# A state-space stage put in another order: sine and cosine tables, turned powers, modulation tiles and one modulation row

### Which function is being tuned?

```python
c_act = silu(c)
ada = einsum('bd,lde->lbe', c_act, ada_w) + ada_b          # modulation: shifts, scales, gates
h = _modulate(_rmsnorm(x, norm_mix_pre[0]), sh_m, sc_m)
# _s5_mixer
u = h @ w_in
delta = exp(log_step); mag = exp(a_re * delta); ang = a_im * delta
lb = mag * (cos(ang) + i sin(ang))
bb = (lb - 1) / a * b                                      # per group of 16 channels, 64 states
state[t] = lb * state[t-1] + bb @ u[t]
y = gelu(re(c @ state) + d_skip * u)
z = y @ w_out
y = z[..., :D] * sigmoid(z[..., D:])
x = x + g_m * _rmsnorm(y, norm_mix_post[0])
h = _modulate(_rmsnorm(x, norm_ffn_pre[0]), sh_f, sc_f)
x = x + g_f * _rmsnorm((silu(h @ gate) * (h @ up)) @ down, norm_ffn_post[0])
```

### Which lines change?

ScalarE takes both table activations ahead of the second input copy (`u_out(1)`), and the fourth spread ahead of the copies of the third power. The fourth power is turned into banks 0 to 3, each as the third power's copy leaves it, in place of banks 4 and 7. TensorE multiplies modulation tiles 4 to 7 at other places, 14 and 15 among the products with w_out; the second batch's row is copied after two gelus in place of before them. The third batch's row, its turn and its columns move from the norm before the feed-forward into the feed-forward's first group.

```diff
--- before.py
+++ after.py
@@ -354,7 +354,7 @@
 
         def power_bank(j, c, h):
 
-            return 2 * c + h if j == 2 else (4, 7)[h]
+            return 2 * c + h if j >= 2 else (4, 7)[h]
 
 
         @block.sync
@@ -518,21 +518,21 @@
             turned_power(1)
             spread_b(2)
             compact(c_small, 2048, "c_loaded")
+            spread_b(3)
             turned_power(2)
-            spread_b(3)
+            act.wait_ge(S("phase"), 1)
+            act.activation(cos_tab, sin_tab, ACT.Abs).then_inc(S("phase_abs"), 1)
+            spread_c(1)
             turned_power(3)
             u_out(0)
-            spread_c(1)
-            act.wait_ge(S("phase"), 1)
-            act.activation(cos_tab, sin_tab, ACT.Abs).then_inc(S("phase_abs"), 1)
-            spread_c(2)
             act.wait_ge(S("phase_abs"), 1)
             act.wait_ge(S("half_pi"), 1)
             act.activation(cos_tab, cos_tab, ACT.Sin, scale=-TWO_PI, bias=half_pi).then_inc(S("table"), 1)
+            spread_c(2)
+            act.activation(sin_tab, sin_tab, ACT.Sin, scale=TWO_PI).then_inc(S("table"), 1)
             spread_c(3)
+            spread_c(4)
             u_out(1)
-            act.activation(sin_tab, sin_tab, ACT.Sin, scale=TWO_PI).then_inc(S("table"), 1)
-            spread_c(4)
             for _ in range(ACT_PAD):
                 act.nop().then_inc(S("act_filler"), 1)
             for h in range(2):
@@ -565,9 +565,9 @@
                     act.activation(w_hi[qn % 4][:, :], tile(n, i * QUARTER, QUARTER), ACT.Copy
                                    ).then_inc(S("w_hi"), 1)
 
-            ada_rows(1, 7)
             gelu(0)
             gelu(1)
+            ada_rows(1, 7)
             act.wait_ge(S("v"), SLABS)
             split(Q_OUT, AT["w_out", 0], 2)
             gelu(2)
@@ -600,7 +600,7 @@
             act.activation(cols(tab_junk, 10), cols(ones, 0), ACT.Sqrt)
             root("mix0p")
             split(Q_FFN, AT["ffn_gu", 0], 4)
-            squares("ffn0", cols(x, 0, D), cols(hsT, 0, D), "residual_pool", 1, then=lambda: ada_rows(2, 7))
+            squares("ffn0", cols(x, 0, D), cols(hsT, 0, D), "residual_pool", 1)
             normed("ffn0")
 
             act.wait_ge(S("gates"), 2)
@@ -656,6 +656,8 @@
                 if blocks_ == 1:
                     part("gu", 0)
                     gated_result(j)
+                else:
+                    ada_rows(2, 7)
                 part("gu", 1)
                 silu(0)
                 part("gu", 2, 0, 2)
@@ -1127,7 +1129,6 @@
             dve.wait_ge(S("gates"), 1)
             residual("mix0p", [cols(zz, b * D, D) for b in range(TB)], psum[:, 2 * BANK:4 * BANK], zz)
             normed("ffn0")
-            ada_cols(2, 6)
             split(Q_FFN, AT["ffn_gu", 0], 2, last=False)
             dve.wait_ge(S("modulation"), 1)
             modulate("ffn0", 8, A_SHF, hT)
@@ -1181,6 +1182,7 @@
                     product(0)
                     item_places(j + 1)
                 else:
+                    ada_cols(2, 6)
                     part("gu", 1)
                     product(0)
                 part("gu", 2, 0, 2)
@@ -1533,8 +1535,7 @@
                         if j < 2 and r >= 2:
                             pe.wait_ge(S("bbT_act"), r - 1)
                         if j == 3:
-                            pe.wait_ge(S("bbT_act"), 10 + c)
-                            pe.wait_ge(S("bbT_dve"), 2 + c)
+                            pe.wait_ge(*((S("bbT_dve"), 1 + c) if h else (S("bbT_act"), 9 + c)))
                         for k in range(4):
                             mm = pe.transpose(bank(power_bank(j, c, h), k * P, P),
                                               cols(wide_b[j], c * 1024 + (4 * h + k) * P, P), ident)
@@ -1627,24 +1628,24 @@
                                                start=False, stop=(b == STRIDE - 1 and c == 1))
                 mm.then_inc(S("y_ssm"), 1)
 
+            project(0)
             turn_power(2)
-            project(0)
+            ada(1, 7, 4)
             project(1)
             turn_power(3)
+            ada(1, 7, 5)
             project(2)
             pe.wait_ge(S("bbT_act"), 12)
             pe.wait_ge(S("bbT_dve"), 4)
-            ada(1, 7, 4)
             v(0)
+            project(3)
             tap_products(0)
-            project(3)
-            ada(1, 7, 5)
+            ada(1, 7, 6)
             tap_products(1)
             v(1)
-            ada(1, 7, 6)
             project(4)
+            ada(1, 7, 7)
             project(5)
-            ada(1, 7, 7)
             v(2)
             ada(1, 7, 8)
             project(6)
@@ -1657,12 +1658,11 @@
             y(0)
             ada(1, 7, 11)
             y(1)
+            y(2)
             pe.wait_ge(S("ada_rows"), 2)
             ada(2, 7, 12)
-            y(2)
-            ada(2, 7, 13, 14)
             y(3)
-            ada(2, 7, 15)
+            ada(2, 7, 13)
             ada_turn(1, 5)
 
             for i in range(4):
@@ -1672,12 +1672,10 @@
                 if i >= 2:
                     pe.wait_ge(S("z_gated"), TB * (i - 1))
                 up_product(Q_OUT + 4 * i, Z_BANKS[i % 2], s_hi, s_lo, T, 0, 0 if i == 0 else None)
-                ada(2, 7, *((), (24,), (25,), (26,))[i])
+                ada(2, 7, *((14,), (15, 24), (25,), (26,))[i])
             pe.wait_ge(S("z_gated"), 4 * TB)
             gates(1, 4)
             ada(2, 7, 27)
-            ada_turn(2, 6)
-            pe.wait_ge(S("ada_cols"), ADA_COLS[2])
             turned("ffn0", xn)
 
             def swiglu(tag, blocks_, groups, x_hi, x_lo, width, h_, h_hi, h_lo, q0, j):
@@ -1710,6 +1708,7 @@
                     pe.wait_ge(S(tag + "_lo"), g + 1 + j * groups)
                     if blocks_ == 2 and g == 0:
                         pe.wait_ge(S("gate_row"), 1)
+                        pe.wait_ge(S("ada_cols"), ADA_COLS[2])
                     for i in range(2):
                         qn = q0 + quarters_before(groups, "dn", g) + i
                         pe.wait_ge(S("w_lo"), qn + 1 + j * E_QUARTERS)
@@ -1724,6 +1723,8 @@
                 if blocks_ == 1:
                     combine(j)
                     turn_places(j)
+                else:
+                    ada_turn(2, 6)
                 up(1)
                 turn(0)
                 if blocks_ == 1:
```

### What does the profiler show before the change?

The page is one execution under the profiler, slowest core; times in us unless marked ns, Lnnn a source line. Parts: engine busy times, 40 slices in busy tenths (PEclk is TensorE's granted clock), DMA queues, the critical chain, the costliest instruction groups (busy, mean ns, idle before and its releaser), DMA issues.

```text
span 1660.5 us, 24320 instructions
## 1 busy us (share of the span) xinstructions
PE 1561.2 (94%) x8374; PEld 1211.6 (73%) x8374; DVE 1250.6 (75%) x1630; ACT 1014.5 (61%) x1278; POOL 65.9 (4%) x36
## 2 busy tenths in 40 slices
PE   4798989999999879999999999999999999999997
PEld 2665767888665468887887887887887887887885
DVE  7673454554433178989989989988998998998997
ACT  4512454443312147877877877877877886876884
POOL 0000010000000010001001001001001001001000
PEclk9888999999998969999999999999999999999999
DMA  9367974534640727987987897887987997897860
GB/s 399 147 230 309 393 306 174 213 136 175 247 167 36 312 88 303 376 346 303 369 363 298 354 376 288 370 360 287 379 351 296 372 375 292 350 376 301 354 253 25
DMA packets 34018, 475.26 MB, mean 286 GB/s; under 512 B 4016, under 2 KB 4144, under 8 KB 4912
## 3 DMA queue, kind: packets, MB, share of 16 engines
q1 hardware_dynamic: 33968, 474.57, 72.0%
HBM read 473.51 MB, written 1.05 MB: 286 GB/s over the span
## 4 chain that ended last, share of the span: by engine, by line
PE 89%; DVE 4%; issue 2%; ACT 2%; DMA 0%; ACTq 0%; DVEq 0%
PE psum L1503 23%; PE psum L1505 23%; PE psum L1504 23%; PE psum L1916 2%; PE psum L1469 2%; PE psum L1704 2%; PE psum L1883 2%; PE psum L1559 1%; PE psum L1754 1%; DVE hT L1421 1%; PE psum L1597 1%; PE psum L1774 1%; PE psum L1938 1%; PE psum L1493 1%; PE psum L1834 1%
## 5 line engine op out<-in xcount | busy, mean ns | idle before, releaser
L1082 DVE TENSOR_TENSOR w_lo<-ring,w_hi 128x1024 fp32r<-128x1024 f32 x738 | 901.4, 1244 | 181.6 <-ACT w_hi L565 156.8
L565 ACT ACTIVATE w_hi<-ring 128x1024 fp32r<-128x1024 f32 x754 | 794.2, 1065 | 257.4 <-PE psum L1505 256.7
L1503 PE MATMUL psum<-w_hi,xe_hi 128*128 128x512 f32 x896 | 359.0, 401 | 12.9 <-DVE w_lo L1082 6.7
L1504 PE MATMUL psum<-w_hi,xe_lo 128*128 128x512 f32 x896 | 355.2, 396 | 0.0
L1505 PE MATMUL psum<-w_lo,xe_hi 128*128 128x512 f32 x896 | 355.0, 396 | 0.0
L1503 PEld LDWEIGHTS psum<-w_hi,xe_hi 128*128 128x128 f32 x896 | 168.9, 188 | 61.3 <-DVE w_lo L1082 13.0
L1505 PEld LDWEIGHTS psum<-w_lo,xe_hi 128*128 128x128 f32 x896 | 168.9, 188 | 40.9
L1504 PEld LDWEIGHTS psum<-w_hi,xe_lo 128*128 128x128 f32 x896 | 169.0, 189 | 39.1
L1503 PE MATMUL psum<-w_hi,e_hi 128*128 128x512 f32 x448 | 185.6, 414 | 0.0
L1505 PE MATMUL psum<-w_lo,e_hi 128*128 128x512 f32 x448 | 177.5, 396 | 0.0
L1504 PE MATMUL psum<-w_hi,e_lo 128*128 128x512 f32 x448 | 177.0, 395 | 0.0
(11 more groups left out here) (332 smaller groups left out, 1447.3 us busy)
## 6 DMA issues: line engine op xcount, KB each, us to landing
ring<-in_e_gu SPq DMA_DIRECT2D x112, 2048.0 KB, 9.4
ring<-in_e_dn SPq DMA_DIRECT2D x56, 2048.0 KB, 7.8
ring<-in_ada SPq DMA_DIRECT2D x28, 2048.0 KB, 9.5
ring<-in_ffn_gu SPq DMA_DIRECT2D x11, 2048.0 KB, 8.9
ring<-in_ffn_dn SPq DMA_DIRECT2D x5, 2048.0 KB, 8.0
ring<-in_w_out SPq DMA_DIRECT2D x4, 2048.0 KB, 11.7
ring<-in_w_in SPq DMA_DIRECT2D x2, 2048.0 KB, 16.4
ring<-in_wo SPq DMA_DIRECT2D x2, 2048.0 KB, 11.0
```

The lines of the kernel that those rows point to most:

```text
L565: act.activation(w_hi[qn % 4][:, :], tile(n, i * QUARTER, QUARTER), ACT.Copy).then_inc(S("w_hi"), 1)
L1082: ins = dve.tensor_tensor(w_lo[qn % 4][:, :], tile(n, i * QUARTER, QUARTER), w_hi[qn % 4][:, :], ALU.subtract)
L1503: pe.matmul(dst, hi, w_hi[qn % 4][:, o:o + BANK], start=first, stop=False)
L1504: pe.matmul(dst, lo, w_hi[qn % 4][:, o:o + BANK], start=False, stop=False)
```

### How fast was the old version?

| | us |
|---|---|
| time before, median of 3 runs | 1661.81 (1660.6 to 1663.88) |
| the profiled execution's own time | 1662.31 |
| its span in the profile | 1660.5 |

### What was expected?

The prediction took TensorE's own order of work to bound the stage, its idle holes being what can be won. Terms summed to 21.1 us, less some 2 and 2 us, net about 18 us: 1644 us, range 1635 to 1655.

### Faster or slower?

Change in run time: -0.26%.

| | us |
|---|---|
| after, median of 17 runs | 1656.51 (1653.24 to 1660.52) |
| before, median of 17 runs beside them | 1661.03 (1656.88 to 1667.91) |
| ratio after / before | 0.9974, 95% interval 0.9962 to 0.9986 |
| the profiled execution of after, and its span | 1653.24, 1651.4 |

The change makes the kernel faster by 0.26% (4.5 us between the medians), far from the 18 us that were forecast. The profiled execution of after is the shortest of its 17, 3.3 us under their median, and the one of before lies 1.3 us above its own, so the two spans differ by more, 9.1 us.

A forecast was written before the change was run, and what follows sets the result against it.

The forecast's parts named there:

- The bound: State-space stage, 48 to 173 us: TensorE's own order of work sets the end; only its idle holes can be won.
- The stage's gain: Up to the first product with w_out: holes and slow work sum to 21.1 us, less some 2 and 2 us.
- slow passes: Second state products at half speed, 3.3 us more, and about 3.5 us in the taps and third projection around them.
- new holes: Taken off: some 2 us for the third output pass, uncovered for gelu, and 2 us for holes coming up elsewhere.
- The step that failed: Tiles 14 and 15, 1.9 us each, only move behind the first products with w_out: no gain, no loss.
- Downstream TensorE is dense and nothing there takes it back.: Behind the state-space stage: TensorE is dense, so the net gain of about 18 us is kept.
- The rival of the prediction: Weight stream, full 160 to 220 us, delays tiles 12 to 15 and w_out; with new pauses 1666 us; slower given 0.03.
- The third batch's row: Norm before the feed-forward: the row leaves ScalarE's part of it, 0.6 us.

### Why was the prediction wrong?

The main cause of the small gain is the place of modulation tiles 14 and 15. The change multiplies them behind the first and second group of products with w_out. Their slots are those of the third and fourth w_out tile, and modulation tiles 24 to 26 stand behind these two in the single in-order weight queue. So tile 24 was asked for at 171.3 us, when tile 15 had been multiplied, and TensorE, due for it at 170.9 us, waited 12.6 us and then ran 5.6 us at the granted clock 0.50. The stretch from the first product with w_out to the first of the feed-forward grew from 67.5 to 86.5 us, 19.0 us of the 30.5 by which it starts earlier: 3.7 us are the two tiles' products themselves, moved from ahead of it into it, and 15.3 us are lost to the wait and the slow clock. With tiles 24 to 26 put ahead of the w_out tiles in the queue the wait went, the stretch was 71.2 us (the 67.5 of before and the 3.7) and the kernel took 1645.6 us (ratio to before 0.9900, against 0.9974 for the change). With the two tiles put back ahead of the turn the stretch was 67.4 us and the time 1650.2 us (ratio 0.9929). The kernel before with nothing changed but these two tiles took 1677.4 us against 1663.0 us, with the same wait of 12.7 us.

Point by point:

- **The bound.** That TensorE's own order sets the end of the state-space stage, and that its idle holes are what can be won: right. Between 48 and 173 us nearly all waits named (for the third spread, for the banks, for the second input copy, for gelu, for tile 15) shrank or went.
- **The stage's gain.** The forecast was 21.1 us of holes and slow passes less 4 for new holes, with the two moved tiles as neutral. The first product with w_out came 30.5 us earlier. Of that, two tiles' products (3.7 us) left the stretch, and 1.0 us was there before the change acts (a first turn of the modulation row at 38.25 us against 39.27). The rest, 25.8 us, is 8.7 more than the 17.1 forecast. From that first turn to the first product with w_out, before and then after (length; busy us of PE, PEld, DVE, ACT, POOL; granted clock; DMA share; GB/s):

```profile
39.27:173.08 133.81, 111.38 (x1792) 79.44 (x1793) 80.23 (x167) 42.50 (x49) 0.00 (x0) 0.86 0.62 242
```

```profile
38.25:142.56 104.31, 95.09 (x1760) 70.29 (x1761) 77.17 (x165) 42.35 (x49) 0.00 (x0) 0.97 0.70 274
```

TensorE's idle time fell from 22.4 to 9.2 us, 13.2 us where 10.3 were forecast, and its busy time, without the two tiles, by 12.6 us where the forecast had 6.8 us of slow passes. The passes that were left out of it are, among others, the third power's transposes (from 3.65 to 1.91 us) and the last tile's products ahead of the turn (from 2.78 to 1.90). The third input projection (5.50 us in place of 3.72), which the forecast placed around the state products behind the second input copy, stands some 20 us ahead of them, behind the wait for the banks. Part of the 8.7 us may be chance: in two kernels with the same stage and edits only behind it, the first product with w_out came 2.1 and 5.9 us later than in the changed kernel's profiled execution. What a hole costs beyond itself was seen when the fourth power was put back into banks 4 and 7: 5.9 us of waits, where there had been 0.4, delayed the state products behind them by 8.4 us.
- **The step that failed.** "Tiles 14 and 15 only move behind the first products with w_out, inside the dense stretch: no gain, no loss." TensorE's work did only move. What was left out is that the end of a tile's products is also the event that lets its slot be filled. The tile table and the queue's timeline of before already had it: the two w_out tiles were asked for at 163.2 and 172.3 us, the second of them right at the end of tile 15's products (172.24 us). In place of "no loss" the runs showed a wait of 12.6 us and 5.6 us at half the clock, 15.3 us lost together.
- **"Downstream TensorE is dense and nothing there takes it back."** Wrong for the same reason: it was dense before because the tiles had been asked for in time.
- **The rival of the prediction** was a weight stream too slow for the shortened stage, with new pauses. It pointed at the right resource and at the wrong reason. The DMA was busy 0.40 of the time in the 28.3 us ahead of the wait, and the wait appeared in full, 12.7 us, in the kernel before with only tiles 14 and 15 moved, where the first product with w_out came 5.0 us earlier and not 30.5. The pauses without a releaser did not grow (3.65 us, and 4.72 before).
- **The third batch's row.** Forecast as 0.6 us won in the norm. That gain is not seen: from the last modulation tile's products to the first of the feed-forward it took 10.8 us before, 10.6 after and 10.4 with the row put back into the norm. VectorE now waits for the turned row (8.05 us idle until 241.3 us) ahead of its splits for the second group; TensorE waits 1.48 us for the first of them and later runs at the granted clock 0.50, from about 244 to 247.3 us. The stretch from the first product of the feed-forward to the first of its third group grew from 24.6 to 28.7 us. With the row back in the norm it was 26.2 us, so the move itself costs some 2.5 us in the traces; the other 1.6 us goes with a granted clock of 0.93 in the stretch, 1.00 before. By the times this cost is not resolved (1653.8 us with the row back, ratio 0.9953, its interval overlapping that of the change).
- **What stays open.** The two profiled executions differ by 9.1 us and the medians by 4.5 us. The profiled one of after is the shortest of 17 runs; what differs in the longer ones was not seen. And how much the sine table's place is worth alone is open: with it behind the second input copy, VectorE took the table up at 76.0 us in place of 69.95 and a foreseen wait cost 1.6 us; in the one trace of that kernel a pause of 2.1 us followed, which ended 1.6 us after an instruction packet had landed and which nothing ties to the table.

On the DMA, the Trainium skill, DMA: Bandwidth & Descriptors, "Issuing engines are not separate DMA queues", says that transfers started by several engines run on the same 16 DMA engines and interleave, and that this saves only the time to start them. In this trace the issue of a tile takes 0.33 to 0.54 us, and the wait ahead of it is what is long: slot 4 was free at 140.0 us and tile 24 was issued at 171.3 us, 31 us later, because SyncE stood at another tile's wait. Whether issuing tiles 24 to 26 from another engine would serve as well as the new order of the one queue did, no run here tried.

On the clock, the trace shows the granted clock 1.00 up to 170.9 us, 0.50 from 183.5 to 189.1 us behind 12.6 us of idleness, and tile 24's 16 products in 3.64 us where tile 15's took 1.92. The Trainium skill, TensorE: Matmul & The Clock Gate, "What's actually happening", has the two levels 1.2 and 2.4 GHz and says that activity, not rest, releases the faster one. The trace agrees.

### What carries over to other kernels?

When work is moved later, ask what its end releases, and not only whether its engine has room for it: the last reader of a buffer sets when the next transfer into it may start, and in an in-order queue also when everything behind that transfer may start, into whatever slot. A DMA share of 0.40 right ahead of a long wait for a DMA is the sign: the queue was held, not full. And where many small waits of the engine that bounds the kernel lie close together, price them with the slow clock behind them: here 5.9 us of waits cost 8.4 us. And before a difference of a few us is read off one trace, see how far the same mark moves between kernels that do not differ ahead of it: here by 5.9 us.

### What did the hardware show?

TensorE pauses in the state-space stage, mostly in and around its smallest matmuls, with no semaphore in sight, and each pause ends just after instructions have landed. In the output passes (96 matmuls in some 2.3 us) the changed kernel has:

```profile
120.01 1.41 PE L1616 MATMUL psum<-work 32*32 32x256 f32 x32 [2.08 <-issue]
```

The pauses of over 0.4 us between 100 and 170 us add up to 4.72 us before, 3.65 us after and 4.61 us with the new order of the queue, and the place of each shifts from kernel to kernel. The trace also holds the packets by which instructions are fetched over DMA. Those of queue 8 are 16 KB each:

```profile
q8 instruction: 34, 0.56, 0.1%
```

In the changed kernel such packets landed at 118.55, 124.83 and 132.18 us, and the three pauses ended at 120.01, 126.21 and 133.57 us: 1.46, 1.38 and 1.39 us later. The same holds in all eight kernels: of the 24 pauses of 0.2 us or more without a releaser between 40 and 172 us, every one ends 1.2 to 1.6 us after the landing of such a packet, though the packets come 3 to 21 us apart. So these pauses are most likely TensorE waiting for its own instructions; no run took instructions away to test it, and many packets land without a pause. The Trainium skill, Runtime: NRT & Kernel Launch, "Instruction fetch mechanics", says that an engine's instructions are fetched in blocks of 16 KiB over DMA and that crossing a block is mostly hidden. The packets agree in size; in this stage, if the reading is right, the crossing is not hidden, at up to 3.21 us a pause.
